# The first mixer of a two-block kernel: other order of stages, meta tokens' products in pairs

## The diff under test

- The gate rows are made ahead of the eight projections, and their decays follow while the projections run. The retention's decay weights are made there too, once, into a buffer of their own.
- The rotation stands between the projections, four tiles at a time.
- The retention's four jobs come first, the mLSTM's after. The six steps of modulations stay at the first six jobs.
- The norm of the retention's heads is done between the mLSTM's jobs. The first half of the `w_out` product (four of eight blocks of rows) is issued ahead of the mLSTM's norm, the second half behind it.
- The 16 meta tokens' products, in the projections 2, 3, 6, 7 and in `w_out`, are split in two halves of the columns, which write to rows 0 and 64 of one bank.
- Three of the meetings of all engines and many waits of VectorE and ScalarE on themselves are gone. The loads of the experts start after the second meeting, which now stands behind the last transposes of the heads.

The core of the diff:

```diff
+        gate_rows = ar(8 * TOKS, "p (r t) -> p r t", r=8)[0:4]
+        ret_w = ar(H1 * 3 * TOKS, "p (h j t) -> p h j t", h=H1, j=3)
+        head_mean, head_var = (ar(3 * H1, "p (t h) -> p t h", t=3) for _ in range(2))
...
+        def column_groups(r, n):
+
+            if r > N_META:
+                return [(slice(0, r), slice(0, n))]
+            return [(slice(64 * u, 64 * u + r), slice(u * (n // 2), (u + 1) * (n // 2))) for u in range(2)]
+
+        def rows_at(t, r, half):
+
+            if r > N_META:
+                return ps[2 * t + half][:r, :]
+            return ps[2 * t][64 * half:64 * half + r, :]
...
-                        last = mm(ps[base + t][:r, 0:w.shape[2]], x[:, half * kts + k, off:off + r], w[:, k, :],
-                                  start=half + k == 0, stop=half == len(views) - 1 and k == kts - 1)
+                        for rows, cols in column_groups(r, w.shape[2]):
+                            last = mm(ps[base + t][rows, 0:cols.stop - cols.start], x[:, half * kts + k, off:off + r], w[:, k, cols],
...
-        JOBS = [("mlstm", h) for h in range(H1)] + [("ret", h) for h in range(H1)]
+        JOBS = [("ret", h) for h in range(H1)] + [("mlstm", h) for h in range(H1)]
+        PROJ_BASE = (0, 4, 0, 0, 0, 4, 0, 4)
+        HEAD_ROUNDS = {4: ((0, 1), ()), 5: ((2,), (0, 1)), 6: ((), (2,))}
+        RET_PARTS = [(N_META, slice(0, 1)), (P, slice(1, 3))]
...
-            rows_product(pe, views[:-1], xT, tiles, n=KT)
+            rows_product(pe, views[2:-1], xT, tiles, n=KT, at=KT // 2)
...
-            sp.wait_ge(phase_ended, 20)
+            sp.wait_ge(phase_ended, 8)
...
+            group_act(0)
+            for h in range(H1):
+                for r, js in RET_PARTS:
+                    w = ret_w[:r, h, js, :]
+                    act.wait_ge(exps_asked, due(act, exps_asked))
+                    ACTV(w, w, ACT.Exp).then_inc(exps_ready, up(exps_ready))
+            for g in range(1, 7):
+                group_act(g)
...
+            group_act(7)
...
+            for f in range(4):
+                act.wait_ge(xnT_ready, due(act, xnT_ready, 1 if f else 1 + KT))
+                ACTV(yT[:, f, :], ps[f][:, 0:TOKS], ACT.Copy, scale=pc("ret_gn_g", f)).then_inc(xnT_read, up(xnT_read))
+            for t in range(3):
+                head_root_act(t)
...
+                asked, scaled_now = HEAD_ROUNDS.get(n + 1, ((), ()))
+                for t in scaled_now:
+                    scale_heads(0, t)
+                for t in asked:
+                    centre(0, t)
+            for step, t in ((centre, 0), (centre, 1), (scale_heads, 0), (centre, 2), (scale_heads, 1), (scale_heads, 2)):
+                step(1, t)
+            for f in range(4, 8):
+                dve.wait_ge(xnT_ready, due(dve, xnT_ready, 1 if f > 4 else 5))
+                TS(yT[:, f, :], ps[6 + f % 2][:, 0:TOKS], pc("mlstm_gn_g", f % 4), None, ALU.mult).then_inc(xnT_read, up(xnT_read))
...
+            def turn_pairs_pe(i0):
+
+                for i in range(4):
+                    mm(ps[4 + i][:, 0:TOKS], C["rot"], rot_in[:, i0 + i, :], start=True, stop=True).then_inc(products_ready, up(products_ready))
+
             for q in range(4):
                 for k in range(KT):
-                    last = mm(ps[q][0:4, 0:TOKS], wgate1[:, k, 4 * q:4 * q + 4], uT[:, k, :], start=k == 0, stop=k == KT - 1)
+                    last = mm(ps[4 + q][0:4, 0:TOKS], wgate1[:, k, 4 * q:4 * q + 4], uT[:, k, :], start=k == 0, stop=k == KT - 1)
             last.then_inc(proj_ready, up(proj_ready))
-            pe.drain().then_inc(phase_ended, 1)
-            pe.wait_ge(phase_ended, phase_end(pe))
-
-            for i in range(8):
-                mm(ps[i][:, 0:TOKS], C["rot"], rot_in[:, i, :], start=True, stop=True).then_inc(products_ready, up(products_ready))
-            pe.drain().then_inc(phase_ended, 1)
-            pe.wait_ge(phase_ended, phase_end(pe))
-
+            project_pe(0)
+            pe.wait_ge(products_read, due(pe, products_read))
+            project_pe(1)
+            pe.wait_ge(proj_read, due(pe, proj_read))
+            project_pe(2)
+            pe.wait_ge(proj_read, due(pe, proj_read))
+            turn_pairs_pe(0)
+            pe.wait_ge(proj_read, due(pe, proj_read))
+            project_pe(3)
+            pe.wait_ge(products_read, due(pe, products_read))
+            turn_pairs_pe(4)
+            pe.wait_ge(proj_read, due(pe, proj_read))
+            project_pe(4)
+            pe.wait_ge(products_read, due(pe, products_read))
+            project_pe(5)
+            pe.wait_ge(proj_read, due(pe, proj_read))
+            project_pe(6)
+            pe.wait_ge(proj_read, due(pe, proj_read))
+            project_pe(7)
+            pe.wait_ge(proj_read, due(pe, proj_read, 2))
+            pe.wait_ge(softplus_out, due(pe, softplus_out, 3))
...
+            pe.wait_ge(heads_normed, due(pe, heads_normed, 3))
+            pe.wait_ge(products_read, due(pe, products_read))
+            for f in range(4):
+                turn_heads_pe(f, f)
+            pe.wait_ge(xnT_read, due(pe, xnT_read, 4))
+            pe.wait_ge(mixed_read, due(pe, mixed_read))
+            rows_product(pe, w_out_pieces[:2], yT, TILES, n=KT)
+            pe.wait_ge(heads_normed, due(pe, heads_normed, 3))
+            pe.wait_ge(ada_copied, ADA_STEPS)
+            for f in range(4, 8):
+                if f >= 6:
+                    pe.wait_ge(xnT_read, due(pe, xnT_read))
+                turn_heads_pe(f, 6 + f % 2)
             pe.drain().then_inc(phase_ended, 1)
+            pe.wait_ge(xnT_read, due(pe, xnT_read, 2))
+            rows_product_by_tile(pe, w_out_pieces, yT, TILES)
```

More of the change, by code:

```diff
@@ L256, in build @@
         wgate1 = ar(KT * 16, "p (k c) -> p k c", k=KT)
+        gate_rows = ar(8 * TOKS, "p (r t) -> p r t", r=8)[0:4]
+        ret_w = ar(H1 * 3 * TOKS, "p (h j t) -> p h j t", h=H1, j=3)
+        head_mean, head_var = (ar(3 * H1, "p (t h) -> p t h", t=3) for _ in range(2))
+        heads_flat = heads_out.rearrange("p m t c -> p (m t c)")
+        b_rows = heads_flat[0:4, 0:2 * TOKS].rearrange("p (d t) -> p d t", d=2)
+        ahead, behind = (heads_flat[:, at:at + 3 * TOKS].rearrange("p (j t) -> p j t", j=3) for at in (D, 2 * D))
+        head_sq = conv_flat[:, 0:512]
         prm_rows = [rot_in.rearrange("p h t -> p (h t)")[:, i * P:(i + 1) * P] for i in range(3)]
@@ L314, in by_token @@
                     for k in range(kts):
-                        last = mm(ps[base + t][:r, 0:w.shape[2]], x[:, half * kts + k, off:off + r], w[:, k, :],
-                                  start=half + k == 0, stop=half == len(views) - 1 and k == kts - 1)
+                        for rows, cols in column_groups(r, w.shape[2]):
+                            last = mm(ps[base + t][rows, 0:cols.stop - cols.start], x[:, half * kts + k, off:off + r], w[:, k, cols],
+                                      start=half + k == 0, stop=half == len(views) - 1 and k == kts - 1)
                 last.then_inc(piece_used, up(piece_used))
@@ L330, in build @@
         n_inputs_a = 2 + 2 + sum(len(b) for b in PARAMS) + 3
-        lf_row, b_row = gate_rows[:, 6, :], gate_rows[:, 7, :]
+        g_rows1, m_rows, em_rows, lf_rows = (gate_rows[:, i:i + 2, :] for i in (0, 2, 4, 6))
         def g_row(d): return gate_rows[:, d, :]
@@ L354, in rows_product @@
                         for half in range(2):
-                            last = mm(ps[base + 2 * t + half][:r, :], xT[:, at, off:off + r],
+                            last = mm(rows_at(base // 2 + t, r, half), xT[:, at, off:off + r],
                                       w[:, k, half * BANK:(half + 1) * BANK], start=at == 0, stop=at == n - 1)
@@ L368, in rows_product_by_tile @@
             for t, (r, off) in enumerate(tiles):
-                for half in range(2):
-                    for k in range(w.shape[1]):
-                        last = mm(ps[2 * t + half][:r, :], xT[:, first + k, off:off + r],
+                for k in range(w.shape[1]):
+                    for half in range(2):
+                        last = mm(rows_at(t, r, half), xT[:, first + k, off:off + r],
                                   w[:, k, half * BANK:(half + 1) * BANK], start=False, stop=first + k == KT - 1)
@@ L1004, in _, with group_act @@
             act.wait_ge(phase_ended, phase_end(act))
-            for g in range(8):
+            act.wait_ge(softplus_in, due(act, softplus_in))
+            ACTV(em_rows, lf_rows, ACT.Abs).then_inc(act_order, up(act_order))
+            act.wait_ge(act_order, own(act, act_order))
+            ACTV(em_rows, em_rows, ACT.Exp, scale=-1.0).then_inc(act_order, up(act_order))
+            act.wait_ge(act_order, own(act, act_order))
+            ACTV(em_rows, em_rows, ACT.Ln, bias=1.0).then_inc(softplus_out, up(softplus_out))
+            act.wait_ge(softplus_in, due(act, softplus_in))
+            ACTV(em_rows, em_rows, ACT.Exp, scale=-1.0).then_inc(softplus_out, up(softplus_out))
+            def group_act(g):
```

(127 more changed lines are left out.)

131 lines of the change are left out of this document (17 added, 114 removed).

## What the kernel has to compute

```python
u = _rmsnorm(h, norm_g)
proj = jnp.einsum('bnd,dk->bnk', u, w_in)
rq, rk, rv, rg, mq, mk, mv, mo, gate_pre = jnp.split(proj, SPLIT_AT, axis=-1)   # 8 x 512 columns, 16 gates
# branch 1: retention, 4 heads of 128, both directions
rq = _rotary(rq, pos) * (RET_DK ** -0.5); rk = _rotary(rk, pos)
y_ret = _head_norm(ret, ret_gn_g) * jax.nn.silu(rg)
# branch 2: mLSTM, 4 heads of 128, both directions
qk = jax.nn.silu(_centred_conv(jnp.concatenate([mq, mk], axis=-1), conv_w, conv_b))
hm = jax.nn.sigmoid(mo) * (h_f + h_b)
y_m = _head_norm(hm, mlstm_gn_g)
h = h + jnp.concatenate([y_ret, y_m], axis=-1) @ w_out
```

## Baseline

| | before |
|---|---|
| time, median of 3 | 2828.83 us (2828.71 to 2841.51) |
| profiled execution | 2835.56 us, span 2833.7 us |
| PE busy | 2455.0 us (87%) |
| VectorE busy | 924.3 us (33%) |
| ScalarE busy | 449.1 us (16%) |
| DMA | mean 278 GB/s, 789.11 MB |
| PE busy, 30 to 176 us (projections) | 145.62 us, granted clock 1.00 |
| PE busy, 176 to 211 us (gates) | 18.00 us, clock 0.76 |
| PE busy, 232 to 350 us (jobs, norm) | 94.17 us, VectorE 84.62 us, clock 0.79 |
| PE busy, 350 to 365 us (norm) | 4.03 us, VectorE 11.36 us, clock 0.50 |

### Its profile

How to read it: one execution, slowest core, us unless ns; L and a number is a source line. 1 busy time by engine, 2 the same in 40 slices (tenths; PEclk the granted TensorE clock), 3 DMA queues, 4 the chain that set the end, 5 groups by cost and what they waited for, 6 DMA issues and landing times. The chain is left out here.

```text
span 2833.7 us, 43073 instructions
## 1 busy us (share of the span) xinstructions
PE 2455.0 (87%) x19389; PEld 1321.6 (47%) x19389; DVE 924.3 (33%) x1788; ACT 449.1 (16%) x810; POOL 85.1 (3%) x93
## 2 busy tenths in 40 slices
PE   6978687988999998999999999887686889689995
PEld 4524334333343333434444443365675878355552
DVE  1216734410423222241304141147547440332222
ACT  1021110110111010121202121122023220000001
POOL 0001000000000000000000000000000100000000
PEclk9987787999999999999999999998888999799998
DMA  5314533899999998999999999951010024369997
GB/s 185 119 60 146 181 138 140 315 417 406 410 413 423 416 414 375 380 404 423 407 410 409 412 401 416 411 215 60 2 38 1 3 95 149 142 248 423 422 422 285
DMA packets 129423, 789.11 MB, mean 278 GB/s; under 512 B 17473, under 2 KB 19785, under 8 KB 65113
## 3 DMA queue, kind: packets, MB, share of 16 engines
q1 hardware_dynamic: 125785, 773.78, 67.7%
q0 software_dynamic: 3456, 12.58, 1.1%
HBM read 774.79 MB, written 11.53 MB: 277 GB/s over the span
## 5 line engine op out<-in xcount | busy, mean ns | idle before, releaser
L3048 PE MATMUL bank<-ring,arena 128*34 128x462 f32 (+1 forms) x3072 | 676.1, 577 | 75.8 <-DMA ring<-in_w_up 53.7
L3048 PEld LDWEIGHTS bank<-ring,arena 128*34 128x34 f32 x3072 | 177.1, 114 | 438.7 <-issue 416.3
L3071 PE MATMUL bank<-ring,arena 128*34 128x512 f32 (+1 forms) x1536 | 339.1, 559 | 0.6 <-DVE arena L2038 0.6
L3071 PEld LDWEIGHTS bank<-ring,arena 128*34 128x34 f32 x1536 | 102.9, 112 | 219.7 <-issue 200.0
L305 PE MATMUL bank<-arena,ring 128*128 128x256 f32 (+1 forms) x688 | 159.8, 395 | 2.7 <-DVEq L2222 1.0
L305 PEld LDWEIGHTS bank<-arena,ring 128*128 128x128 f32 x688 | 134.6, 196 | 28.3 <-issue 1.9
L2031 DVE TENSOR_TENSOR arena<-arena,bank 34x462 f32<-34x462 f32 (+1 forms) x96 | 95.3, 1086 | 153.6 <-ACT arena L1094 153.4
L3527 PE MATMUL bank<-ring,arena 128*64 128x256 f32 x992 | 111.3, 380 | 6.8 <-DMA ring<-in_moe_w_up 6.0
L1094 ACT ACTIVATE arena<-bank 34x462 f32<-34x462 f32 (+1 forms) x96 | 85.5, 1037 | 191.2 <-PE bank L3048 191.2
L315 PE MATMUL bank<-ring,arena 128*128 128x512 f32 (+1 forms) x224 | 98.8, 596 | 0.0
L3527 PEld LDWEIGHTS bank<-ring,arena 128*64 128x64 f32 x992 | 73.7, 137 | 48.3 <-issue 16.8
(11 more groups left out here) (651 smaller groups left out, 2852.0 us busy)
## 6 DMA issues: line engine op xcount, KB each, us to landing
ring<-in_w_gate SPq DMA_DIRECT2D x128, 1408.0 KB, 12.6
ring<-in_w_up SPq DMA_DIRECT2D x128, 1408.0 KB, 12.3
ring<-in_w_down SPq DMA_DIRECT2D x128, 1408.0 KB, 10.8
ring<-in_w_in SPq DMA_DIRECT2D x46, 1024.0 KB, 7.8
ring<-in_moe_w_down SPq DMA_DIRECT2D x33, 1024.0 KB, 16.1
ring<-in_moe_w_gate SPq DMA_DIRECT2D x31, 1024.0 KB, 14.9
ring<-in_moe_w_up SPq DMA_DIRECT2D x31, 1024.0 KB, 17.3
ring<-in_ada_w SPq DMA_DIRECT2D x24, 1024.0 KB, 7.3
```

What stands on the lines that cost most here:

```text
L3048: last = mm(ps[c][row:row + CAP, 0:n], xsT[:, e, k, :], w[:, at:at + n], start=k == 0, stop=k == KT - 1)
L3071: last = mm(ps[6][row:row + CAP, c:c + n], hidT[:, j, :], w[:, at - m * PIECE:at - m * PIECE + n], start=j == 0, stop=j == FT - 1)
```

## Measured

New time over old: 0.9741, so faster.

The kernel with the change took 2759.51 us (median of four runs, 2754.5 to 2764.95) against 2833.97 us before (four runs, 2828.71 to 2841.51): ratio 0.9741, 95% interval 0.9714 to 0.9768. A second set of four runs of it, on the chip of the last experiment, gave 2764.28 us against 2832.65 us, ratio 0.9758 (0.9724 to 0.9792).

The account below looks back on a forecast made before the run. In the first mixer TensorE was taken to set the end where dense, and chains between engines where it waits. Gains of 18 + 14 - 3 + 43 = 72 us gave 2757 us, range 2738 to 2778 us.

Parts of the forecast that it names:

- Ahead of the jobs: First mixer before the jobs: of 26 us TensorE gate and rotation time, 18 us gained; halved meta-token passes save 14 us.
- The 8 us that were kept: Ahead of the jobs: about 8 us stay for the rotation at full clock and exposed reads of banks.
- The pairs run side by side: Projections: a third of the 512-column passes is halved, saving 14 us, as the modulations already run paired halves.
- The jobs: Retention and mLSTM jobs: no shorter; the mLSTM's carry the first norm on VectorE, estimated 3 us more.
- Behind the jobs: Norm wait, transposes and w_out, 86 us together: w_out about 36 us, exposed transposes and waits 7 us, 43 us gained.
- The gain reaches the end: After the mixer: the 72 us reach the end undiminished, because the experts' loads still have slack.
- The way to a slower end: Experts' loads come late, experts start starved, mLSTM's jobs stretch: 2844 us; chance 0.01 for slower by over 0.5%.
- the tail: Behind the jobs: w_out about 36 us plus exposed transposes and waits of 7 us.

Follow-up runs that it names:

- the last experiment: The change with gates behind the projections, retention's norm behind the jobs and all of `w_out` behind the last transposes: 2805.43 us, against 2764.28 us for the change beside it.

## Review

### Why the prediction came out right, and which of its terms were off

The main cause of the 74.5 us (2833.97 to 2759.51 us) is that three chains for which TensorE waited in the first mixer now run beside its products. The mixer's last product ends 73.5 us sooner (413.44 to 339.97 us). With the gates put back behind the projections, the retention's norm behind the jobs and all of `w_out` behind the last transposes, the mixer ended 40.1 us later and the kernel took 2805.43 us, where the change measured beside it took 2764.28 us. The second cause is the pairs: with the meta tokens' products whole again the mixer ended 19.9 us later and the kernel took 2780.99 us. The remaining 13.5 of the 73.5 us (some 4 us less if a higher clock in the jobs of the first of these two kernels is taken out) lie with what no run undid, so their parts are argued only: the rotation among the projections, the gates' chain merged over both directions, the dropped meetings, the order of the jobs. One part can be read: with the gates put back behind the projections TensorE waited 12.24 us for their chain, where it waited 17.00 us before the change, so the merged form and the dropped meeting are worth 4.8 us there together.

- **Ahead of the jobs (forecast 18 us by shorter waits and 14 us by pairs).** The transposes that open the jobs start 217.03 - 184.79 = 32.2 us sooner. The pairs took 4 x (21.24 - 17.87) = 13.5 us of it, which leaves 18.7 us. The 8 us that were kept for the rotation and for reads of banks came as 2.01 + 2.00 us of products and 0.17 + 1.44 + 1.95 us of waits, 7.6 us.
- **The pairs run side by side (forecast from the modulations, where halves of 256 columns took 0.11 us a pass).** A projection lost 3.37 us; exact halving of its 16 meta passes of 0.43 us would be 3.4 us. The Trainium skill, TensorEngine Tiling (Array Packing), section Key Properties, says that a change of tiling mode drains TensorE. No such cost shows here: 3.37 of 3.4 us arrived, though the products go over from pairs on rows 0 and 64 to whole tiles in each piece of weights.
- **The jobs (forecast 3 us longer).** From the row transposes to the start of the norm behind the last job they took 328.44 - 217.03 = 111.4 us before and 297.44 - 184.79 = 112.7 us after, 1.2 us longer. The norm put among them costs 2.4 us, shown by two kernels at the same granted clock that differ there in its place alone. The longest wait left in the mixer, 7.19 us ahead of the last job's mix (1.07 us before), is in these 112.7 us. The forecast had no term for the clock in the jobs: up to the last mix they took 98.6 and 101.3 us in two profiles of the change, at 0.83 and 0.81 from 223 to 247 us, and 94.7 us at 1.00 in the kernel whose only edit, `w_out` late, lies behind the jobs.
- **Behind the jobs (forecast 43 us).** From the start of that norm to the last product it was 85.0 us and is 42.5 us: 42.5 us gained. Two terms were mis-sized by about the same amount on opposite sides. `w_out` was put at 36 us and took 21.51 + 9.27 + 8.96 = 39.7 us, since its first 48 passes took 21.5 us at a granted clock of 0.85, where two times 9.27 us would have been the rate at 1.00. (The 34.28 + 10.67 us before, less 7 us for the pairs, would already have given 38 us.) The transposes and waits still exposed were put at 7 us and took 2.8 us.
- **What a wait costs (not in the sum).** The forecast took TensorE's waits at face value. With the gates put back behind the projections a wait of 12.24 us, 10.3 us longer than in the change, moved the mixer's end by 18.9 us; 6.9 us of that is the products right behind it, which ran at a granted clock of 0.66 instead of 1.00. The Trainium skill, TensorE: Matmul & The Clock Gate, section What's actually happening, says that the throttled clock is the default and activity releases it; the products behind this wait agree, with 3.20 us where they take 1.75 us at the full clock. The jobs do not fit it, where the clock stood at 0.83 with TensorE busy for 24.00 of 24.00 us. Before the change, too, the first job ran so (2.93 and 3.20 us for these products), which the forecast counted in no term.
- **The gain reaches the end (forecast undiminished, since the experts' loads have slack).** The first product of the experts follows the mixer's last by 42.5 us, 43.0 us before, with the DMA idle ahead of it. The last load that the ring has room for is issued at 340.01 us, 42 us ahead of that product, and the next at 395.20 us, when a slot is free. The way to a slower end, experts that start starved, did not come.

The forecast of 2757 us missed the median by 2.5 us. So close a hit is luck in part: errors of 4 us in the tail cancelled, the clock's part was inside terms that did not name it, and the gain was 74.5 us instead of 72 us, but from a time before that came out at 2833.97 us and not at the 2828.83 us that the forecast started from.

### What to carry to other kernels

Read idle time of the engine that sets the end stage by stage, and ask of each wait what other work is ready by then: a chain that needs only early data goes ahead, a product that needs half of its input starts on that half. Waits in different places added up here (18.9, 11.0 and 9.9 us alone, 40.1 us together, and to within some 3 us when the clock's part is taken out). A wait of TensorE can cost more than itself: one that was 10.3 us longer moved the end by 18.9 us, 6.9 us of it in products that ran at the low clock behind it. Products with few rows of output can be split by columns into two that run side by side; here that gave 3.37 us in each projection, where TensorE was dense.

### What the runs showed that was not expected

TensorE's granted clock fell while the engine was busy without a gap: 24.00 of 24.00 us busy from 223 to 247 us at 0.83 (0.81 in a second profile of the change). The kernel with whole meta products and the one with the gates put back behind the projections showed it too, from the same step of the program on: the fourth step of modulations took 8.02 to 8.62 us in these four profiles. The three kernels in which the retention's norm, the first half of `w_out` or both had been moved, one of them with the same code up to there, had 1.00 in the stretch from 223 to 247 us and 7.08 us for that step. The two levels of the clock are 1.2 and 2.4 GHz, so 0.83 is a mean over both. The profiles thus split by the program. But executions of one kernel differ too: the change took 2754.5 us at a mean clock of the whole execution of 0.947, and 2764.95 us at 0.944. How an edit behind the jobs could act on the clock ahead of it is not shown, and whether the program or chance decides it stays open.
